# Second score product of the attention with half the contraction, in the two row halves of the array

## The edit

The low queries no longer meet the low keys: the second score product contracts 64 rows, high queries with low keys, where it contracted 128. For this the queries are loaded with high and low parts swapped in every second block of 128, so that even steps have the high queries in the upper rows and odd steps in the lower ones. The four products with high keys (and the causal mask) go one behind each step's transposes, and the four with low keys follow together, alternating between the row halves. Score banks go from 3 to 4, banks for the transposes from 3 to 2, sigmoid buffers from 4 to 8. ScalarE does the four copies of a block first and then the four sigmoids. The value term and the gate of a finished row move from GpSimd in the attention to VectorE in the last stage, with a load of the gate for each of its 32 chunks.

```diff
-    ZB, RB = 3, 3
-    KB, PB = 4, 3
+    ZB, RB = TPC, 2
+    KB, PB = 2 * TPC, 3
...
-                for tile, part, src in ((q_sb, 0, "sqh"), (q_sb, 1, "sql"), (khi, 0, "skh"), (khi, 1, "skh"), (klo, 0, "skl"), (klo, 1, "skl")):
+                by_turn = lambda ap: ap.rearrange("e (b two t) -> e b two t", two=2, t=P)
+                for part in range(2):
+                    for two in range(2):
+                        src = "sqh" if part == two else "sql"
+                        sp.dma_start(by_turn(q_sb[part * SD:(part + 1) * SD, t].bitcast(F32))[:, :, two], by_turn(d[src][hh, t])[:, :, two]).then_inc(chunk_in[k], 16)
+                for tile, part, src in ((khi, 0, "skh"), (khi, 1, "skh"), (klo, 0, "skl"), (klo, 1, "skl")):
...
-                def finish_row(r):
...
+                for part in range(4):
+                    split_w_out(part)
...
+            def scores_high(h, k):
...
+                pe.matmul(bank[:, 0:w], q_sb[:, t:t + P], khi[:, s], start=True, stop=False)
+                if c == j:
+                    pe.matmul(bank[:, q * P:w], identb[:], maskb[:], start=False, stop=False)
+
+            def scores_low(n):
+                for q in range(TPC):
+                    k = TPC * n + q
+                    _, r, c, j, _ = STEPS[k % N]
+                    w, bank = width(k % N), z[k % ZB]
+                    t, s, e = c * CH + q * P, slice(j * CH, j * CH + w), slice(q % 2 * SD, (q % 2 + 1) * SD)
+                    pe.matmul(bank[:, 0:w], q_sb[e, t:t + P], klo[e, s], start=False, stop=True).then_inc(z_done, 1)
...
                 for n in range(NC):
+                    ahead = not last or n + 2 < NC
                     for q in range(TPC):
-                        k = TPC * n + q
-                        turn(k)
-                        if n == NC - 1 and q == TPC - 1:
-                            weigh(n - 1)
-                        if not last or k + LEAD < N:
-                            scores(k + LEAD)
-                    if 0 < n < NC - 1:
+                        turn(TPC * n + q)
+                        if ahead:
+                            scores_high(h, TPC * (n + 2) + q)
+                    if ahead:
+                        scores_low(n + 2)
+                    if n:
                         weigh(n - 1)
...
+                for n in range(NC):
+                    for q in range(TPC):
+                        k = TPC * n + q
...
+                        act.copy(turned[:, k % TB, t:], rt[k % RB][:, t:]).then_inc(turned_done, 1)
...
+                    for q in range(TPC):
+                        if not last or n + 2 < NC:
+                            gate_of(h, TPC * (n + 2) + q)
...
+                for k in range(MH):
+                    dve.scalar_tensor_tensor(out=sbt[:, p, k], in0=sbt[:, p, k], scalar=dynm(v_e, k), in1=gz[:, p, k],
+                                             op0=ALU.add, op1=ALU.mult).then_inc(e["gate_done"], 1)
```

More of the change, by code:

```diff
@@ L755, in stage_attend @@
         ident, identb, maskb = sb("ident", [P, P]), sb("identb", [P, P], BF16), sb("maskb", [P, P], BF16)
-        lowsum, osum, gate = sb("lowsum", [SD, CH]), sb("osum", [SD, 2, CH]), sb("gate", [SD, 2, CH])
-        vrow, v_e = sb("vrow", [NT, SH * SD]), sb("v_e", [SD, SH * NT])
+        lowsum, osum = sb("lowsum", [SD, CH]), sb("osum", [SD, 2, CH])
         ig, fg, soft, b, u, top, m = (sb(n, [P, P]) for n in ("ig", "fg", "soft", "b", "u", "top", "m"))
@@ L766, in stage_attend @@
         acc = [ps(f"acc{k}", [P, CH]) for k in range(2)]
-        const, v_in, ve_tr, ve_done = sem("const"), sem("v_in"), sem("ve_tr"), sem("ve_done")
+        const = sem("const")
         chunk_in = [sem(f"chunk_in{k}") for k in range(NCH)]
@@ L771, in stage_attend @@
         rt_done, turned_done, av_done = sem("rt_done"), sem("turned_done"), sem("av_done")
-        low_done, sum_done, add_done, gated = sem("low_done"), sem("sum_done"), sem("add_done"), sem("gated")
-        gate_in, o_st = [sem("gate_in0"), sem("gate_in1")], [sem("o_st0"), sem("o_st1")]
+        low_done, sum_done = sem("low_done"), sem("sum_done")
+        o_st = [sem("o_st0"), sem("o_st1")]
         held = sem("held")
@@ L792, in load_chunk @@
                 t, hh = slice(k * CH, (k + 1) * CH), (slice(h * SD, (h + 1) * SD) if isinstance(h, int) else bass.ds(h * SD, SD))
-                for tile, part, src in ((q_sb, 0, "sqh"), (q_sb, 1, "sql"), (khi, 0, "skh"), (khi, 1, "skh"), (klo, 0, "skl"), (klo, 1, "skl")):
+                by_turn = lambda ap: ap.rearrange("e (b two t) -> e b two t", two=2, t=P)
[4 more added lines that the diff above has]
+                for tile, part, src in ((khi, 0, "skh"), (khi, 1, "skh"), (klo, 0, "skl"), (klo, 1, "skl")):
                     sp.dma_start(tile[part * SD:(part + 1) * SD, t].bitcast(F32), d[src][hh, t]).then_inc(chunk_in[k], 16)
                 sp.dma_start(dw[:, k * TPC:(k + 1) * TPC, :], d["dw"][h, k]).then_inc(chunk_in[k], 16)
-            def load_gate(r, h):
-                c, hh = NCH - 1 - r, (slice(h * SD, (h + 1) * SD) if isinstance(h, int) else bass.ds(h * SD, SD))
-                sp.dma_start(gate[:, r % 2], d["sbz"][hh, c * CH:(c + 1) * CH]).then_inc(gate_in[r % 2], 16)
             for tile, row in ((fg, MH), (ig, 0)):
                 sp.dma_start(tile[:], d["gates"][row:row + MH, :].rearrange("h (c t) -> (h c) t", t=P)).then_inc(g_in, 16)
-            sp.dma_start(vrow[:], d["sbv"][1:S + 1, :].rearrange("(b r) e -> r b e", r=P)[P - 1]).then_inc(v_in, 16)
             load_chunk(NCH - 1, 0)
-            load_gate(0, 0)
-            load_gate(1, 0)
             for k in range(NCH - 2, -1, -1):
@@ L815, in head @@
                     c = NCH - 1 - r
+                    sp.wait_ge(sum_done, NCH * h + (r + 1 + SUM0))
+                    sp.sem_inc(held, 1)
                     if not last:
-                        sp.wait_ge(sum_done, NCH * h + (r + 1 + SUM0))
-                        sp.sem_inc(held, 1)
                         load_chunk(c, h + 1)
-                    sp.wait_ge(gated, NCH * h + (r + 1))
-                    sp.sem_inc(held, 1)
                     hh = slice(h * SD, (h + 1) * SD) if isinstance(h, int) else bass.ds(h * SD, SD)
@@ L824, in head @@
                                  osum[:, r % 2].rearrange("e (j t) -> e j t", j=TPC)).then_inc(o_st[r % 2], 16)
[L825 to L828, removed]
                 if not last:
@@ L853, in _ @@
             pool.memset(mprev_row[:], 0.0).then_inc(g_const, 1)
-            pool.wait_ge(ve_done, 1)
             with pool.Fori(0, SH) as h:
@@ L864, in split_w_out @@
                     pool.tensor_tensor(wlo, raw, whi.bitcast(F32), ALU.subtract).then_inc(wout_step, 1)
-                def finish_row(r):
[L867 to L884, removed]
+                pool.wait_ge(wout_in, 16 * h + 16)
+                pool.sem_inc(held, 1)
+                for part in range(4):
+                    split_w_out(part)
         @block.tensor
@@ L888, in _ @@
             pe.wait_ge(const, 6)
[L889 to L892, removed]
             pe.wait_ge(g_dve, 4)
@@ L897, in _ @@
             pe.transpose(rt[0][:, 0:P], u[:], ident[:])
-            pe.transpose(rt[2][:, 0:P], b[:], ident[:]).then_inc(g_pe, 1)
+            pe.transpose(z[3][:, 0:P], b[:], ident[:]).then_inc(g_pe, 1)
             pe.wait_ge(g_dve, 11)
@@ L906, in _ @@
             pe.transpose(rt[1][:, 0:P], m[:], ident[:]).then_inc(g_pe, 1)
-            pe.wait_ge(ve_done, 1)
             pe.wait_ge(g_dve, 20)
@@ L910, in _ @@
             pe.sem_inc(av_done, AV0)
-            def head(h, last):
[L913 to L924, removed]
+            def scores_high(h, k):
+                n, r, c, j, q = STEPS[k % N]
+                if q == 0:
+                    pe.wait_ge(chunk_in[j], h * 144 + (144 if k < N else 288))
+                pe.wait_ge(keep_done, N * h + (k + 1))
+                w, bank = width(k % N), z[k % ZB]
+                t, s = c * CH + q * P, slice(j * CH, j * CH + w)
+                pe.matmul(bank[:, 0:w], q_sb[:, t:t + P], khi[:, s], start=True, stop=False)
[5 more added lines that the diff above has]
+                    _, r, c, j, _ = STEPS[k % N]
+                    w, bank = width(k % N), z[k % ZB]
+                    t, s, e = c * CH + q * P, slice(j * CH, j * CH + w), slice(q % 2 * SD, (q % 2 + 1) * SD)
+                    pe.matmul(bank[:, 0:w], q_sb[e, t:t + P], klo[e, s], start=False, stop=True).then_inc(z_done, 1)
+            def head(h, last):
                 def turn(k):
@@ L964, in lead_in @@
             def lead_in():
[L965 to L976, removed]
+                for n in range(2):
+                    for q in range(TPC):
+                        scores_high(0, TPC * n + q)
+                    scores_low(n)
             lead_in()
@@ L994, in _ @@
             act.activation(soft[:], soft[:], ACT.Ln, bias=1.0).then_inc(g_act, 1)
-            act.wait_ge(ve_tr, 1)
```

(50 more changed lines are left out.)

## What the kernel has to compute

```python
def _stick_breaking(q, k, v):
    q = q.astype(f32) * (d ** -0.5)
    for blk in range(S // Q_BLOCK):
        qb, kb, vb = q[:, t0:t1], k[:, :t1], v[:, :t1]
        z = jnp.einsum('bthd,bshd->bhts', qb, kb)
        log_beta = jax.nn.log_sigmoid(z)
        log_keep = jnp.where(strict, jax.nn.log_sigmoid(-z), 0.0)
        after = lax.cumsum(log_keep, axis=3, reverse=True) - log_keep
        A = jnp.where(strict, jnp.exp(log_beta + after), 0.0)
        outs.append(jnp.einsum('bhts,bshd->bthd', A, vb))
...
h_sb = _stick_breaking(...)
h_sb = h_sb.reshape(B, S, SB_WIDTH).astype(x.dtype) * jax.nn.silu(sb_z)
y = jnp.concatenate([h_ml, h_sb], axis=-1) @ w_out
```

## Where the time went without the edit

| what | value |
|---|---|
| time, median of 3 (lowest to highest) | 3964.56 us (3962.25 to 3967.8) |
| the profiled execution's own time | 3965.55 us |
| its span in the profile | 3963.8 us |
| granted TensorE clock, mean over the span | 0.977 |
| busy time of TensorE matmuls | 3773.9 us, 95% |
| busy time of VectorE | 2419.5 us, 61% |
| busy time of ScalarE | 1810.0 us, 46% |
| busy time of GpSimd | 766.3 us, 19% |

### Its profile

One profiled execution on the slowest core, in us unless ns is written; L12 is line 12 of the kernel. 1 busy time (PEld: TensorE's weight loads), 2 busy tenths in 40 slices (PEclk: granted clock), 3 DMA queues, 4 the chain that ended last, 5 costly groups with the idle time before them and its releaser, 6 DMA issues. The chain is left out here.

```text
span 3963.8 us, 66544 instructions
## 1 busy us (share of the span) xinstructions
PE 3773.9 (95%) x21459; PEld 2920.9 (74%) x21459; DVE 2419.5 (61%) x3264; ACT 1810.0 (46%) x3782; POOL 766.3 (19%) x594
## 2 busy tenths in 40 slices
PE   6399999999999999998999999999999999799998
PEld 2388878887887888775767676767676777588887
DVE  2578862323222111224898988898898899566665
ACT  2433321112122111213777776777677777455554
POOL 0212200002332231000121212121212121223322
PEclk8699999999999999998999999999999999899999
DMA  7752232225555443234120212121212120266554
GB/s 270 274 179 90 88 134 112 90 93 202 187 185 186 137 140 122 104 119 151 30 79 26 78 31 72 34 70 37 67 37 67 37 66 9 83 183 184 186 180 132
DMA packets 259511, 451.04 MB, mean 114 GB/s; under 512 B 32420, under 2 KB 139300, under 8 KB 252807
## 3 DMA queue, kind: packets, MB, share of 16 engines
q1 hardware_dynamic: 249464, 420.78, 32.2%
q0 software_dynamic: 9808, 27.28, 2.4%
HBM read 305.15 MB, written 147.00 MB: 114 GB/s over the span
## 5 line engine op out<-in xcount | busy, mean ns | idle before, releaser
L1086 DVE TENSOR_TENSOR_SCAN a_prod<-a_keep,a_prod,a_zeros 128x512 f32<-128x512 f32 x896 | 1136.7, 1333 | 117.6 <-ACT a_keep L1006 117.6
L1019 ACT COPY a_turned<-a_rt 128x512 f32<-128x512 f32 (+3 forms) x1152 | 656.5, 570 | 404.7 <-PE a_rt L932 388.7
L1006 ACT ACTIVATE a_keep<-a_z 128x512 f32<-128x512 f32 (+3 forms) x1152 | 685.8, 596 | 18.1 <-PE a_z L921 13.4
L932 PE MATMUL a_rt<-a_ident,a_prod 128*128 128x128 f32 x4224 | 666.7, 277 | 15.8 <-DVE a_prod L1086 9.7
L932 PEld LDWEIGHTS a_rt<-a_ident,a_prod 128*128 128x128 f32 x4224 | 494.9, 141 | 212.3 <-issue 83.9
L510 PE MATMUL p_bank<-p_hhi,p_whi 128*128 128x512 f32 (+1 forms) x1344 | 524.8, 390 | 35.2 <-DVE p_hlo L633 29.9
L948 PE MATMUL a_acc<-a_turned,a_dw 128*64 128x256 f32 (+1 forms) x4352 | 532.6, 379 | 0.0
L920 PE MATMUL a_z<-a_khi,a_q 128*128 128x512 f32 (+1 forms) x1144 | 525.3, 459 | 7.6 <-issue 5.0
L510 PE MATMUL p_bank<-p_hlo,p_whi 128*128 128x512 f32 (+1 forms) x1344 | 524.1, 390 | 0.0
L510 PE MATMUL p_bank<-p_hhi,p_wlo 128*128 128x512 f32 (+1 forms) x1344 | 524.0, 390 | 0.0
L948 PEld LDWEIGHTS a_acc<-a_turned,a_dw 128*64 128x64 f32 x4352 | 291.3, 136 | 195.6 <-issue 63.7
(11 more groups left out here) (210 smaller groups left out, 4732.2 us busy)
## 6 DMA issues: line engine op xcount, KB each, us to landing
p_hraw<-scratch_hT SPq DMA_DIRECT2D x42, 2048.0 KB, 7.8
n_xt<-in_x SPq DMA_DIRECT2D x8, 2048.0 KB, 11.0
scratch_hT<-n_hout SPq DMA_DIRECT2D x8, 2048.0 KB, 7.4
a_khi<-scratch_skh SPq DMA_DIRECT2D x128, 128.0 KB, 2.9
a_klo<-scratch_skl SPq DMA_DIRECT2D x128, 128.0 KB, 3.0
m_xt<-in_x SPq DMA_DIRECT2D x32, 512.0 KB, 4.0
out_y<-m_ot SPq DMA_DIRECT2D x32, 512.0 KB, 2.9
n_wada<-in_w_ada SPq DMA_DIRECT2D x4, 2048.0 KB, 15.3
```

The source lines that it names most:

```text
L932: last = pe.transpose(rt[k % RB][:, i * P:(i + 1) * P], prod[:, n % PB, i, q * P:(q + 1) * P], ident[:])
L1006: act.activation(keep[:, k % KB, 0:w], z[k % ZB][:, 0:w], ACT.Sigmoid, scale=-Z_SCALE).then_inc(keep_done, 1)
L1019: act.copy(turned[:, k % TB, t:], rt[k % RB][:, t:]).then_inc(turned_done, 1)
L1086: dve.tensor_tensor_scan(prod[:, n % PB, q, 0:w][:, ::-1], keep[:, k % KB, 0:w][:, ::-1], zeros[:, 0:w], first, ALU.mult, ALU.add).then_in ...
```

## Forecast, written ahead of the run

The prediction took TensorE to bound the attention, with VectorE and ScalarE close behind. Of about 115 us saved it counted on 85 and took 5 back: 3964.6 - 85 + 5, about 3885 us, range 3850 to 3965.

## Timing with the edit

The edit hardly moved the run time (+0.46%).

The changed kernel takes 3984.78 us (median, 3981.19 to 3985.77) against 3966.01 us beside it: a ratio of 1.0046, 95% interval 1.0034 to 1.0058. It is slower by 19 us. The profiled span went from 3963.8 to 3983.4 us.

The account below looks back on a forecast made before the run.

Parts of the forecast that it names:

- 115 us saved and 35 lost: Attention and last stage: about 115 us off TensorE, only 85 counted on, and 5 us taken back for the last stage.
- TensorE sets the pace of the attention: Attention: TensorE bounds the kernel where the change acts, busy for 590.9 of 600 us.
- Two products in different row halves run at the same time: Second score product: products using different row halves overlap, so half of its time comes off TensorE.
- Half of four products, 0.45 us a full block and 115 us in all: Low-key products, 0.23 us each, four a full block: TensorE loses about 0.45 us a block, about 115 us over 8 heads.
- Small stalls from two banks and four copies in a row, 30 us off the gain: Attention: four copies, then four sigmoids, with two transpose banks likely cause small stalls; 85 of 115 us counted on.
- Three engines near their limits: Attention: TensorE, VectorE and ScalarE would all run near their limits, so 85 us was counted on, not 115.
- The 4.95 us of ScalarE a block: Attention: sigmoid and copy take about 1.24 us a step, 4.95 a block, where a full block would last about 5.15.
- VectorE, which was to set a floor: Attention: VectorE's scans set a floor of about 175 us a head, where a head without the 115 us needs 181.
- The row ends are off the path: Attention: the moved row ends were off the path, as GpSimd was busy for only 122.5 of 600 us.
- 5 us for the last stage: Last stage: the moved row ends add four small VectorE operations a chunk, under a busier TensorE; costs 5 us.
- The strongest way to the other side: Attention: halves do not overlap, regrouped ScalarE work stalls TensorE about 0.15 us a block; some 4010 us; slower given 0.14.

## Review

### Why the prediction was wrong

The main cause: to put the half-height products side by side, the kernel takes on a new order and gives a transpose bank away, and that costs more than the products save. With the low products alone put back to 128 rows the kernel took 4043.8 us. So the halves save 59 us (to 3984.8), and the rest of the change costs 78 us (from 3965.6). The forecast was 115 us saved and 35 lost. Of the 99 us between the forecast gain of 80 and the measured loss of 19, 56 are missing from what the halves save, and 43 come from what the rest costs.

- TensorE sets the pace of the attention: right. Two more pairs of half-height products a block, 0.46 us of array time, made a plain block 0.47 us longer.
- Two products in different row halves run at the same time: right. With the low products alone put back to 128 rows, a plain block went from 5.44 to 5.70 us, and in a run of pairs each pair took 0.23 us, what one full-height product takes.
- Half of four products, 0.45 us a full block and 115 us in all: the first step that failed, and the larger one. This term was mis-sized; it measured 0.26 us and 59 us. The prediction took the distance of 0.23 us inside a run of one shape for the price of a pair wherever it stands. The array starts the first pair 0.42 us behind the full-height product, where a full-height one starts after 0.31, and the second pair comes 0.1 us late, with weight loads that began 0.1 us behind the first pair. With each product done twice, that price was paid once and the added pairs were cheap; with the two pairs of a block apart it was paid twice, and the block took 5.73 us for 5.63 before. The Trainium skill, "TensorEngine Tiling (Array Packing)", Tiling Modes, says that a change of tiling mode, not of the tile alone, drains TensorE; the trace agrees, with the 0.1 us ahead of the first pair.
- Small stalls from two banks and four copies in a row, 30 us off the gain: the second step that failed. All that came with the halves costs 78 us. Shown parts of it: a third bank, paid for with an accumulator, brought 19.6 us back and cut the transposes' wait for copies from 69.4 to 4.3 us in 1200; two banks put into the kernel before cost 7 us by themselves, nearly all at the head starts. The prediction weighed the engines' sums over a block and did not follow which copy the third transpose waits for, nor what stands between ScalarE's copies in blocks that are not plain. Nor did it reckon with the clock, which fell at two of six head starts before and at all six after; where it fell in the kernel before, the second block of the head took 1.3 to 1.6 us longer.
- Three engines near their limits: not what happened. The 4.95 us of ScalarE a block were added up from the mean lengths of single instructions, but these overlap: in the changed kernel four sigmoids in a row took 2.07 us together and two copies 1.07, which makes about 4.2 us a block. VectorE, which was to set a floor, stood idle for 181.6 us of 1200, nearly all of it for sigmoids, where it had been 94.4.
- The row ends are off the path: by the trace right of GpSimd's work that was moved, as GpSimd had waited 865.8 of 1200 us for the row sums; wrong of what was left. The copy of the accumulator's lower half stood behind the first of four copies; moved behind the sigmoids, the kernel took 3974.9 us, 9.9 less.
- 5 us for the last stage: it took 1.2 us.
- The strongest way to the other side, halves that do not overlap while the regrouped work of ScalarE stalls TensorE, at 4010 us: its first half did not happen. Its second half did. Without any overlap the time would have been about the 4044 us of the kernel with its low products over 128 rows.

What stays open: the losses above are not independent and do not add up to 78 us. Where the 78 us stand is known: with the low products over 128 rows, a head took 9.5 us longer than before (mean of heads two to seven), 4.0 of it in the six blocks with the end of a row, 1.9 at the end and the start of the head, 1.1 in its sixteen plain blocks, and 2.5 in the rest. How much ScalarE's four-and-four order costs apart from the banks was not run by itself, and neither was the clock. The first head of the changed kernel is 6.65 us longer, 202.15 for 195.50. In it TensorE waited 4.8 us for loads of chunks between 1855 and 1905 us, where it had waited 1.4, and was granted 0.89 of its clock there for 0.99. The load of a chunk is now nine transfers for seven, and the last was issued at 1889.04 for 1880.21 us. That the added transfers are the cause is argued from the trace alone.

### What to carry to other kernels

Price a product in another shape of the array by where it stands: from the last product of the old shape to the first of the next, not by its distance inside a run; and put as many as possible behind one entry. A change that frees an engine by taking a buffer from the hand-over between two others has to be followed step by step through the blocks that are not plain (row ends, loop starts), since there the third buffer was used most, and the granted clock has to be read there as well. Add up an engine's work from the length of several instructions in a row, not from the mean of one. Halving a term and undoing it alone, on top of the rest of the change, separates what the idea gives from what its arrangement costs.

### What the runs showed of the hardware

The clock fell at each head start of the changed kernel. Its windows across one follow. Behind the two times stand the length, the busy time (and instructions) of TensorE, of its weight loads, of VectorE, ScalarE and GpSimd, the granted clock, and the share and rate of the DMA engines:

```profile
2450.00:2460.00 10.00, 6.48 (x47) 4.04 (x46) 6.56 (x8) 4.24 (x10) 0.00 (x0) 0.98 0.38 99
2460.00:2470.00 10.00, 8.66 (x45) 6.05 (x45) 5.36 (x5) 7.34 (x15) 0.00 (x0) 0.68 0.49 128
```

The kernel before, at one of the two head starts where its clock fell, and over 100 us across another, where it did not:

```profile
2450.00:2460.00 10.00, 10.00 (x60) 7.98 (x59) 10.00 (x9) 8.28 (x19) 0.61 (x1) 0.84 0.71 178
...
2200.00:2300.00 100.00, 96.91 (x704) 69.68 (x703) 89.21 (x80) 70.65 (x151) 22.60 (x16) 1.00 0.25 66
```

The changed kernel over the same 100 us, across the start of the same head:

```profile
2200.00:2300.00 100.00, 94.30 (x681) 64.53 (x681) 81.24 (x78) 73.34 (x147) 9.05 (x8) 0.97 0.22 60
```

In the changed kernel TensorE had stood for 1.96 us and then for 2.90, and was granted 0.68 of its clock in the 10 us behind, so a part of them at 1.2 GHz. From the second head of the attention on, the trace has it at 1.2 GHz for 44 us in all, and for 7 us in the kernel before. With the pairs apart and three banks, where the start of a head was 2.9 us shorter, the granted clock was 1.00 over 2000 to 2600 us, and still that kernel was the slower one. With a third bank in the changed kernel the clock fell as much (48 us), and that kernel was level with the kernel before. So the clock alone does not make the loss.

A change of the array's shape showed a price of about 0.1 us each time. From a full-height product to a half-height pair 0.42 us passed, to a full-height product 0.31; from a pair to the full-height transposes 0.44 us, to the next pair 0.33.

VectorE's scans are faster in the kernels without GpSimd's row ends: 1331 ns in the mean before and 1332 with two banks in the kernel before, 1277 to 1281 ns in the changed kernel and the five made from it, where GpSimd is busy for some 30 of 600 us and not for 123. The runs do not show why. In the changed kernel VectorE waited the longer.
